# Gate rows by channel, and the convolution begun in the sample steps, in one decoder layer on eight cores

## The edit

Both gates are computed by channel, as the other four parts of the modulation are, into `mod3`; four products with an identity matrix (fp32) then turn 512 channels into rows, eight times in all, and one buffer `rowq` takes them to `modD`. The bias lies in `bT`, so the 16 bias slices go. The convolution's groups come in the order `CORD`; its first two halves run right after the first scores, the next ten in the four sample steps (3, 3, 2, 2), and 36 are left for the prompt steps. The first two gate blocks run ahead of the first scores, so seven blocks and three of the row turns lie before the prompt steps. The first diagonals are written during the rotary step of the queries. The copies of a sample step's outputs take four sequences at once, 4 copies instead of 16.

```diff
+CORD = (1, 2, 0, 3, 4, 5, 6, 7)
+
+
 def pieces():
 
-    late = [("ada", 2, b) for b in range(8)] + [("ada", v, b) for b in range(8) for v in (3, 4)] + [("ada", 5, b) for b in range(8)]
-    conv = [("conv", i8, c, h) for i8 in range(8) for c in range(3) for h in range(2)]
-    steps = [late[2 * n:2 * n + 2] for n in range(4)]
-    late = late[8:]
-    mixed = []
-    for k in range(24):
-        mixed += [conv[2 * k], conv[2 * k + 1], late[k]]
+
+    def rows(v):
+        out = []
+        for b in range(8):
+            out.append(("ada", v, b))
+            if b > 1 and b % 2 == 0:
+                out.append(("row", v, b // 2 - 1))
+        return out + [("row", v, 3)]
+
+    late = rows(2) + [("ada", v, b) for b in range(8) for v in (3, 4)] + rows(5)
+    conv = [("conv", i8, c, h) for i8 in CORD for c in range(3) for h in range(2)]
+    steps = [late[0:2], conv[0:2]]
+    late, conv = late[2:], conv[2:]
+    for n in (3, 3, 2, 2):
+        steps.append(conv[:n] + late[:2])
+        late, conv = late[2:], conv[n:]
+    nl, nc = len(late), len(conv)
     for n in range(32):
-        steps.append(mixed[72 * n // 32:72 * (n + 1) // 32])
+        steps.append(conv[nc * n // 32:nc * (n + 1) // 32] + late[nl * n // 32:nl * (n + 1) // 32])
     return steps
 
 
-PIECES = pieces()
+PRE_A, PRE_B, *PIECES = pieces()
...
-            for k in range(NBSL, 16 + NBSL):
-                sp.wait_ge(dve_done, ("row", k - NBSL))
-                c0 = ((k - NBSL) % 8) * 256
-                row_out[(k - NBSL) % 2].up(e.dma_start(out=modD[(k - NBSL) // 8, :, c0:c0 + 256], in_=rowsb[(k - NBSL) % 2][:]), k - NBSL)
-                if k < 16:
-                    sp.wait_ge(bsl_in[k % NBSL], k - NBSL)
-                    bias_slice(k)
-            for k in range(2):
-                sp.wait_ge(row_out[k], 14 + k)
+            for g in range(2):
+                for q in range(4):
+                    sp.wait_ge(dve_done, ("row", g, q))
+                    row_out.up(e.dma_start(out=modD[g, :, q * 512:(q + 1) * 512], in_=rowq[:]), (g, q))
+            sp.wait_ge(row_out, (1, 3))
...
-            def ada_rows(v, b, among):
-                r = slot("ada", v, b)[:].rearrange("p (k c) -> p k c", c=256)
-                u = ("ada", v, b)
+            def gate_row(v, q, among):
+
+                u = ("row", v, q)
                 p = ps[take(u, among)]
-                group(p[0:17, 0:256], [(csT[:, kc, :], r[:, kc, :]) for kc in range(16)], u)
-                release("ada", v, b)
+                for b in (2 * q, 2 * q + 1):
+                    pe.wait_ge(dve_done, ("free", ("ada", v, b)))
+                for k in range(4):
+                    ins = e.matmul(p[0:17, k * 128:(k + 1) * 128], lhsT=mod3[:, v // 4, 4 * q + k, :], rhs=identf[:], start=True, stop=True)
+                pe_done.up(ins, u)
...
+            for v, b in [a[1:] for a in PRE_A]:
+                ada_cols(v, b, (4,))
+            pe.wait_ge(rope_in, "all")
             pe.wait_ge(mask_in, "all")
             pe.wait_ge(cache_in, "all")
             pe.wait_ge(state_in, "all")
             pe.wait_ge(act_done, ("v", 9))
             pe.wait_ge(dve_done, "qs")
             scores(0)
+            for i8, c, h in [a[1:] for a in PRE_B]:
+                conv(i8, c, h)
             for n in range(NU):
                 turn_p(n)
                 if n + 1 < NU:
@@ -674,8 +684,8 @@
                 for kind, *a in PIECES[n]:
                     if kind == "conv":
                         conv(*a)
-                    elif a[0] in (2, 5):
-                        ada_rows(*a, (4,))
+                    elif kind == "row":
+                        gate_row(*a, (4,))
                     else:
                         ada_cols(*a, (4,))
...
-                dst, src = (mod1, v) if v < 2 else (mod2, v - 3)
+                dst, src, row = {0: (mod1, 0, 0), 1: (mod1, 1, 1), 2: (mod3, 0, 4), 3: (mod2, 0, 2), 4: (mod2, 1, 3), 5: (mod3, 1, 5)}[v]
                 p = psum(u)
                 dve.go(e.tensor_tensor(out=dst[:, src, 2 * b:2 * b + 2, :], in0=p[:, 0:64].rearrange("p (j c) -> p j c", j=2)[:, :, 0:17],
-                                       in1=bT[:, 2 * (v > 1) + src, 2 * b:2 * b + 2].unsqueeze(2).to_broadcast([128, 2, 17]), op=ALU.add), ("free", u))
+                                       in1=bT[:, row, 2 * b:2 * b + 2].unsqueeze(2).to_broadcast([128, 2, 17]), op=ALU.add), ("free", u))
...
             for i in range(4):
                 for c, (lo, hi) in enumerate(CH):
                     rope("q", i, c, lo, hi, qT[:, 2 * i, lo - 128:hi - 128], qT[:, 2 * i + 1, lo - 128:hi - 128], False)
+                if i == 1:
+                    dve.wait_ge(ident_in, "ident")
+                    dve.wait_ge(kv_out, "all")
+                if 1 <= i < 3:
+                    diagonal(CORD[0], i - 1)
...
-                    for h in range(4):
-                        for x in range(2):
-                            half = slice(64 * x, 64 * x + 64)
-                            for g in range(2):
-                                dve.go(e.tensor_copy(out=dst[half, g, :, :, 4 * b + h], in_=src[half, h, g, x, :, :]), ("free", u))
+                    for x in range(2):
+                        half = slice(64 * x, 64 * x + 64)
+                        for g in range(2):
+                            dve.go(e.tensor_copy(out=dst[half, g, :, :, 4 * b:4 * b + 4].rearrange("p i t h -> p h i t"), in_=src[half, :, g, x, :, :]), ("free", u))
...
+            for v, b in [a[1:] for a in PRE_A]:
+                ada_cols(v, b)
             biggest(0)
             recip(0)
-            dve.wait_ge(kv_out, "all")
-            diagonal(0, 0)
-            diagonal(0, 1)
-            older, later = [], []
-            rows = 0
+            older, later = [], [(a[0], a[1]) for kind, *a in PRE_B if a[2] == 1]
             for n in range(NU):
                 if n > 0:
                     norm(n - 1)
@@ -1124,21 +1136,20 @@
                     sums(i8, c)
                 older, later = later, []
                 for kind, *a in PIECES[n]:
-                    if kind == "ada" and a[0] in (2, 5):
-                        u = ("ada", *a)
-                        dve.wait_ge(bsl_in[rows % NBSL], rows)
-                        if rows >= 2:
-                            dve.wait_ge(row_out[rows % 2], rows - 2)
+                    if kind == "row":
+                        u = ("row", *a)
+                        g, q = a[0] // 4, a[1]
+                        if g + q > 0:
+                            dve.wait_ge(row_out, (g, q - 1) if q > 0 else (0, 3))
                         p = psum(u)
-                        dve.go(e.tensor_tensor(out=rowsb[rows % 2][:], in0=p[0:17, 0:256], in1=bsl[rows % NBSL][:], op=ALU.add), ("free", u))
-                        dve_done.note(("row", rows))
-                        rows += 1
+                        dve.go(e.tensor_copy(out=rowq[:], in_=p[0:17, :]), ("free", u))
+                        dve_done.note(("row", g, q))
                     elif kind == "ada":
```

More of the change, by code:

```diff
@@ L19 @@
 NRING = 4
-NBSL = 5
 CH = [(128, 512), (512, 896), (896, 1280)]
@@ L79, in ring_order @@
     out += [("glu", i) for i in range(8)] + [("k",), ("v",)] + [("q", i) for i in range(4)]
-    for step in PIECES:
+    for step in [PRE_A, PRE_B] + PIECES:
         out += [p for p in step if p[0] == "ada"]
@@ L183, in emit @@
     wa = din("wa", [48, 128, 4096])
-    badaT = din("badaT", [128, 64])
-    badar = din("badar", [2, D])
+    badaT = din("badaT", [128, 96])
     sinkd = din("sinkd", [128, 20])
@@ L224, in emit @@
         xs_in = [landed(f"xs{i}_in") for i in range(2)]
-        bsl_in = [landed(f"bsl{i}_in") for i in range(NBSL)]
-        row_out = [landed(f"row{i}_out") for i in range(2)]
+        row_out = landed("row_out")
         gf_out = [landed(f"gf{i}_out") for i in range(2)]
@@ L262, in emit @@
         mod2 = small("mod2", [128, 2, 16, 17])
-        bT = small("bT", [128, 4, 16])
+        mod3 = small("mod3", [128, 2, 16, 17])
+        bT = small("bT", [128, 6, 16])
+        identf = small("identf", [128, 128])
         wdwT = small("wdwT", [128, 8, 31])
@@ L276, in emit @@
         ln = small("ln", [128, 2, 12])
-        rowsb = [small(f"rowsb{i}", [17, 256]) for i in range(2)]
-        bsl = [small(f"bsl{i}", [17, 256]) for i in range(2)] + [place(f"bsl{i}", [17, 256], F32, TAB + 1024 * (i - 2)) for i in range(2, NBSL)]
+        rowq = place("rowq", [17, 512], F32, TAB)
         tA = place("tA", [128, 384], F32, TAB)
@@ L398, in sp_program @@
             const_in.up(e.dma_start(out=craw[:], in_=cT))
-            const_in.up(e.dma_start(out=bT[:], in_=badaT.rearrange("p (v c) -> p v c", v=4)))
+            const_in.up(e.dma_start(out=bT[:], in_=badaT.rearrange("p (v c) -> p v c", v=6)))
             for t in range(10):
@@ L409, in sp_program @@
                     const_in.up(e.dma_start(out=sink[:], in_=sinkd.rearrange("p (i w) -> p i w", w=4)), "all")
```

(45 more changed lines are left out.)

## What the kernel has to compute

```python
mod = jnp.dot(jax.nn.silu(c), w_ada) + b_ada
sh1, sc1, g1, sh2, sc2, g2 = jnp.split(mod[:, None, :], 6, axis=-1)
u = layer_norm(x) * (1 + sc1) + sh1
...
attn, k_state, v_state = attend(q, k, v, sinks)
glu = glu_a * jax.nn.sigmoid(glu_b)
conv_in = jnp.concatenate([conv_prev, glu], axis=1)
conv = jax.nn.silu(layer_norm(causal_depthwise(conv_in, w_dw, b_dw), cn_gain, cn_bias))
merged = jax.nn.sigmoid(gate_a) * jnp.dot(attn, w_br_attn) + jax.nn.sigmoid(gate_b) * jnp.dot(conv, w_br_conv)
x = layer_norm(ALPHA * x + g1 * jnp.dot(merged, w_out), ln1_gain, ln1_bias)
u2 = layer_norm(x) * (1 + sc2) + sh2
h = jax.nn.silu(jnp.dot(u2, w_ffn_gate)) * jnp.dot(u2, w_ffn_up)
x = layer_norm(ALPHA * x + g2 * jnp.dot(h, w_ffn_down), ln2_gain, ln2_bias)
```

## Baseline

| | before |
|---|---|
| time, median of three runs | 2329.47 us (2326.34 to 2379.83) |
| the profiled execution: its own time, span of its slowest core | 2335.79 us, 2334.3 us |
| spans of the eight cores | 2312.0 to 2334.3 us |
| PE (TensorE matmul) busy | 2060.4 us, 88% of the span |
| DVE (VectorE) busy | 820.7 us, 35% |
| ACT (ScalarE) busy | 437.2 us, 19% |
| the chain that ended last, by engine | PE 75%, DVE 10%, DMA 9%, ACT 3% |
| of it the writes modD<-rowsb | 2% |

### Its profile

How to read it: one execution, slowest core, us unless ns; L and a number is a source line. 1 busy time by engine, 2 the same in 40 slices (tenths; PEclk the granted TensorE clock), 3 DMA queues, 4 the chain that set the end, 5 groups by cost and what they waited for, 6 DMA issues and landing times.

```text
span 2334.3 us, 34389 instructions; the slowest of 8 cores (2312.0 to 2334.3 us)
## 1 busy us (share of the span) xinstructions
PE 2060.4 (88%) x14076; PEld 1211.0 (52%) x14124; DVE 820.7 (35%) x1761; ACT 437.2 (19%) x899; POOL 89.1 (4%) x171
## 2 busy tenths in 40 slices
PE   1239999479999999999888999999999999999994
PEld 1225565356666566665344566644566654566541
DVE  1341135356665422223687111134111124211088
ACT  1211000235554311110256100000000100010012
POOL 0000000000000000000000000000000000000000
PEclk9999999689999999999999999999999999999997
DMA  8997544576764336336535365523366323443432
GB/s 152 212 197 113 81 83 65 93 119 110 121 111 82 79 66 109 72 73 138 151 126 127 73 146 126 127 55 72 73 113 125 59 51 72 86 82 69 82 117 90
DMA packets 36410, 239.14 MB, mean 102 GB/s; under 512 B 4896, under 2 KB 7872, under 8 KB 8512
## 3 DMA queue, kind: packets, MB, share of 16 engines
q0 software_dynamic: 24944, 171.58, 42.1%
q1 hardware_dynamic: 11312, 65.36, 9.0%
HBM read 388.18 MB, written 25.70 MB: 177 GB/s over the span
## 4 chain that ended last, share of the span: by engine, by line
PE 75%; DVE 10%; DMA 9%; ACT 3%; issue 2%; SPq 0%; DVEq 0%; ACTq 0%; POOL 0%; POOLq 0%
PE ps L509 55%; PE ps L559 9%; DMA ring<-wa 4%; PE ps L654 4%; PE ps L774 3%; DMA modD<-rowsb 2%; DMA ring<-wo 2%; DMA sink<-sinkd 1%; DVE tW L1181 1%; DVE XS L1199 1%; DVE XS L1197 1%; PE ps L610 1%; ACT zt L904 1%; ACT zt L897 1%; PE ps L657 1%
## 5 line engine op out<-in xcount | busy, mean ns | idle before, releaser
L509 PE MATMUL ps<-mergedT,ring 128*128 128x384 bf16 x4224 | 692.3, 327 | 11.4 <-DVE XS L1183 5.7
L509 PEld LDWEIGHTS ps<-mergedT,ring 128*128 128x128 bf16 x4224 | 414.7, 98 | 288.4 <-issue 17.3
L509 PE MATMUL ps<-uT,ring 128*128 128x384 bf16 x1536 | 252.1, 326 | 0.0
L509 PE MATMUL ps<-ring,hT 128*128 128x512 bf16 x1128 | 247.4, 379 | 1.3
L559 PE MATMUL ps<-uT,ring 128*128 128x384 bf16 (+2 forms) x1247 | 215.0, 335 | 12.3 <-DVE uT L1002 12.3
L509 PEld LDWEIGHTS ps<-uT,ring 128*128 128x128 bf16 x1536 | 150.2, 98 | 99.4 <-issue 0.2
L509 PEld LDWEIGHTS ps<-ring,hT 128*128 128x128 bf16 x1152 | 112.7, 98 | 135.7
L559 PEld LDWEIGHTS ps<-uT,ring 128*128 128x128 bf16 x1248 | 122.9, 99 | 104.0 <-issue 20.6
L1256 DVE TENSOR_TENSOR hT<-ps,tA 128x384 bf16<-128x384 f32 x66 | 36.8, 558 | 305.9 <-PE ps L509 299.2
L1256 DVE TENSOR_TENSOR hT<-ps,tB 128x384 bf16<-128x384 f32 x66 | 36.8, 558 | 300.1 <-PE ps L509 300.1
L943 ACT ACTIVATE tA<-ps 128x384 f32<-128x384 f32 x66 | 32.5, 492 | 550.3 <-PE ps L509 550.3
(11 more groups left out here) (180 smaller groups left out, 1912.7 us busy)
## 6 DMA issues: line engine op xcount, KB each, us to landing
ring<-w POOLq DMA_DIRECT2D x78, 1024.0 KB, 9.2
ring<-wa POOLq DMA_DIRECT2D x48, 1024.0 KB, 11.3
ring<-wgt POOLq DMA_DIRECT2D x16, 1024.0 KB, 9.3
xs<-xin SPq DMA_DIRECT2D x10, 1024.0 KB, 15.1
XS<-xin SPq DMA_DIRECT2D x9, 1024.0 KB, 5.0
x1D<-XS SPq DMA_DIRECT2D x9, 1024.0 KB, 4.3
XR<-x1D SPq DMA_DIRECT2D x9, 1024.0 KB, 4.9
y_main<-XR SPq DMA_DIRECT2D x9, 1024.0 KB, 3.9
```

Of the source, the lines that this page charges most:

```text
L509: ins = e.matmul(out, lhsT=lhsT, rhs=rhs, start=(i == 0), stop=(i == len(pairs) - 1))
```

## Measured

The kernel now needs 1.0% less time.

The changed kernel takes 2306.22 us (median; lowest 2303.37) against 2329.47 us before. The ratio is 0.9898, with a 95% interval of 0.9883 to 0.9914: some 24 us faster, 1.0%. The ratio leaves out executions in which four cores ran at a lower clock, among them two of the changed kernel's five (2385 and 2400 us).

The account below looks back on a forecast made before the run. TensorE was taken to bound the kernel nearly everywhere except the sample steps, where row writes hold it up. Savings of 26 us (sample steps) and 27 us (prompt steps), together 53 of 2329, gave 2276 us, 2254 to 2302 in 8 of 10 cases.

Parts of the forecast that it names:

- Sample steps 26 us shorter: Sample steps, 402 to 490 us: fewer refills meet slow writes, 12 moved halves fill the waits; 60 to 64 us, not 88.
- Why the writes were slow: Sample steps: two slow gate-row writes, 29.00 and 18.60 us; three rows of 512 columns, not eight of 256, meet fewer.
- Prompt steps 27 us shorter: Prompt steps: lose 31 us of convolution, gain one block and five row turns, keep 16 us idle; 195 to 200 us.
- The softmax chain as the floor: Prompt steps: maxima to next transposes take 4.0 us, besides transposes and scores, so 32 steps need at least some 167 us.
- The single row buffer as the risk: Gate-row staging: every refill waits for a slow write; seven waits cost 119 us, time near 2395 us; chance of slower 0.04.

## Review

### Why the prediction was wrong

The direction was right and the size was not: 53 us were forecast and 24 us came. The cause of the 24 us is the new staging of the gate rows. The changed kernel with all convolution halves put back into the prompt steps kept a ratio of 0.9888 to the kernel before, against 0.9898 with the whole change, while the convolution's part alone, in the kernel before, gave 0.9997. In the kernel before VectorE waited for row writes on all eight cores (32.1 us on the slowest); with the new staging it does on none.

In the table the sample steps run from 402 us into the span to the first transposes of the first prompt step, the prompt steps from there to the gates' projections. "Rows" is the changed kernel with all 48 halves in the prompt steps, "convolution" the kernel before with 12 halves moved to the sample steps, and "written once" the whole change without the later rewrites of the diagonals (seven channel groups then run with the first one's taps).

| | before | rows | convolution | both | both, written once |
|---|---|---|---|---|---|
| sample steps, slowest core, us | 84.6 | 51.3 | 94.0 | 66.5 | 61.2 |
| prompt steps, slowest core, us | 227.0 | 235.1 | 213.2 | 217.1 | 193.7 |
| sample steps, median of eight cores, us | 75.8 | 48.6 | 85.5 | 65.7 | 57.6 |
| prompt steps, median of eight cores, us | 226.4 | 231.6 | 212.6 | 208.4 | 191.6 |
| TensorE idle in the prompt steps, median, us | 16.1 | 21.4 | 29.4 | 28.1 | 16.2 |
| ratio of times | 1 | 0.9888 | 0.9997 | 0.9898 | 0.9766 |

- *Sample steps 26 us shorter* (60 to 64 us, the moved halves running while the chain and the writes go on): they became 18.1 us shorter on the slowest core and 10.1 us on the median core. That row writes hold this stage was read rightly: 29.00 and 18.60 us of the chain before, none after, and without the moved halves the stage falls by 33.3 us (27.2 on the median core). The failed step is that the halves would be hidden. They added 15.2 us (51.3 to 66.5; 17.1 on the median core). The forecast used the same idle time twice: the engine idled because of the row writes, and the change takes those waits away itself.
- *Why the writes were slow* was not read rightly. Most of each long wait passed behind the load of a bias slice that stood ahead of the write in SyncE's queue: the slice landed 19.0 us into the 29.00 us, and 17.8 us into the 18.60. The forecast counted only that fewer and wider rows are staged; the change also takes the slices out of that queue.
- *Prompt steps 27 us shorter*, by the moved work less one block and five row turns, the 16 us of idle time kept: they became 9.9 us shorter on the slowest core and some 18 us on the median core. The moved work was sized about right: TensorE's busy time fell by 29.9 us on the median core. The failed step is that idle time would stay. It was 16.0 to 16.4 us on every core before, and 27.8 to 29.2 us after. Part of the rise came with the new rows alone, which made the stage 8.1 us longer (5.3 on the median core, all of it idle time), where the forecast counted about 1 us for a block and five short row turns; each turn took 0.99 us.
- What raised it was left out of the forecast: VectorE's rewrites of the diagonals, 2.1 to 2.3 us each, which cannot begin before TensorE's last matmul with the old ones and stand in VectorE's order ahead of the copy that frees the bank of the next transposes. With the diagonals written once, idle time is back at 16.2 us, and the ratio falls from 0.9898 to 0.9766; that kernel saves 2.3%, the size of the forecast. The new schedule, about one half to a step, put the two halves that trigger rewrites into two steps for four groups. With both in one step idle time fell from 28.1 us to some 23 us, so this splitting is part of the 12 us, not all.
- The clock came on top. After such waits TensorE ran some microseconds at the lower level (0.50 of full speed, 1.2 GHz). On the core that set the time of the whole change the prompt steps had a mean clock of 0.94 and took 217.1 us, on another core of the same execution 0.98 and 207.8 us, with the same matmuls and idle time within 1.1 us.
- *The softmax chain as the floor* was not passed: steps with one half take 5.5 us, as some steps did before. It is not what kept the stage at 217.1 us.
- *The single row buffer as the risk* did not come about. VectorE's idle time ahead of the row copies (18.2 us over the eight) ends with TensorE's row turns, and no wait for a write is among them; the eight writes landed in 2.8 to 7.5 us on that core.

What stays open: which part of the new staging brings the gain, since no run puts the bias slices back or takes them away alone, and fewer refills, wider rows and a queue without slices came together. How often a core meets the low clock is known from one profile of each kernel only. What the rewrites cost in the kernel before was not tried; that its idle time is the same as without later rewrites lets one suppose little, and does not show it.

### What to carry to other kernels

Idle time that is going to be filled belongs to a wait; if the same change removes that wait, much of the filling work's price comes back (here 15 to 17 of 31 us), so price the two parts one after the other and not side by side. Ask what stands ahead of a slow transfer in its queue before calling the transfer itself slow. When work is dealt out thinner over steps, look for what each piece triggers on another engine: a buffer rewrite that starts at the end of a piece can hide behind the next pieces of the same step, and has less to hide behind when there are few. An instruction that waits long should not stand ahead of a short one that frees a bank: VectorE here took its instructions in order, and TensorE paid for it.

### What the runs showed of the hardware

Small transfers can take long when the weight loads are busy: the 17 KB of a gate row stood in the chain for 29.00 and 18.60 us in the kernel before, most of it behind a bias slice of 17 KB that itself took 21.2 and 21.0 us, and for 27.57 us with the convolution's part alone, while a 1024 KB weight block takes 11.3 us (median) from issue to landing. When the weight loads paused, at 453 us, four transfers of this queue landed about 0.7 us apart. In the kernel before, during the longer of these waits, from 427 to 452 us, the 16 DMA engines were busy 0.94 of the time. The Trainium skill, page "DMA: Bandwidth & Descriptors", section "Issuing engines are not separate DMA queues", says that transfers issued by different engines run on the same 16 DMA engines and interleave; the slow landings at that busy share agree with it, and no run here separates the queues.

A stall of under 2 us can cost as much again: the one at 497 us was 1.72 us long on two cores alike. From one ScalarE copy of transposed probabilities to the next, the step behind it took 10.25 us on the slowest core of the whole change (500.04 to 510.29). On core 2 of the same execution, where the clock was back at 1.00 by 505 us and on the slowest core not before 507 us, it took 8.28 us for the same instructions.
